# Storing the last two h2 tiles from ScalarE's queue, and making the token lists of the last batch ahead of its run counts

## The edit

The stores of h2 tiles 7 and 8 move from SyncE's queue to ScalarE's. SyncE's loop ends one step earlier. In ScalarE's program the copy of turned tile 7 (`h2_turned`) goes ahead of the square of tile 8, and the load of `g_post2` goes behind the copy of turned tile 8. In VectorE's program `slots_of` is split in two; for the last batch `lists_of` runs between the two parts.

```diff
--- before.py
+++ after.py
@@ -701,7 +701,7 @@
                     load_expert(6 - 2 * q)
                 if not looped and q == NQ - 1:
                     load_expert(1)
-                if looped or q >= 1:
+                if looped or 1 <= q < NQ - 1:
                     store_h2(q - 1, 1 - par, looped or q > 1)
                 if looped or q + 1 < NQ:
                     load_x(q + 1, 1 - par, looped)
@@ -726,7 +726,7 @@
                 load_down(n, n)
 
             load_x(0, 0, False)
-            run_steps(sp, w_step, 0, NQ + 1, 4, 8)
+            run_steps(sp, w_step, 0, NQ, 4, 8)
 
 
             sp.wait_ge(y_mm, NQ)
@@ -1155,6 +1155,11 @@
                 act.activation(h2[0:r, par, :], x2[0:r, bass.ds(q, 1), :].rearrange("p a d -> p (a d)"),
                                ACT.Square, accum_out=ss2[0:r, 2 + par:3 + par]).then_inc(sum2_made, 1)
 
+            def store_late_h2(q, par):
+
+                act.wait_ge(h2_made, q + 1)
+                act.dma_start(h2_dram[(q - 1) * P:q * P, :], h2[:, par, :]).then_inc(h2_out[par], 16)
+
             def h2_turned(q, par, looped):
                 cols = rows_of(q, looped)
                 act.wait_ge(h2_tr, q + 1)
@@ -1192,20 +1197,24 @@
 
                     act.dma_start(G2b[:, :], mod_dram[PRM:NC, R_G2 * D:(R_G2 + 1) * D].to_broadcast([P, D])
                                   ).then_inc(more_rows_in, 16)
+                if q == NQ:
+                    store_late_h2(NQ - 2, par)
                 if looped or 1 <= q <= NQ:
                     y_square(q - 1, 1 - par, looped or q > 1)
                 if looped or q + 1 < NQ:
                     m_high(q + 1, 1 - par, half + par, looped or True)
-                if not looped and q == NQ + 1:
-
-                    act.wait_ge(y_mm, NQ)
-                    act.dma_start(g_post2[:, :], g_post_ffn.to_broadcast([P, D])).then_inc(more_rows_in, 16)
-
+                if q == NQ:
                     h2_turned(q - 2, par, True)
                 if looped or 1 <= q <= NQ:
                     x2_square(q - 1, 1 - par, half - (1 - par), looped or q > 1)
-                if looped or 2 <= q <= NQ:
+                if looped or 2 <= q < NQ:
                     h2_turned(q - 2, par, looped or q > 2)
+                if q == NQ + 1:
+                    store_late_h2(NQ - 1, par)
+                    h2_turned(q - 2, par, True)
+
+                    act.wait_ge(y_mm, NQ)
+                    act.dma_start(g_post2[:, :], g_post_ffn.to_broadcast([P, D])).then_inc(more_rows_in, 16)
                 if q in EXP_STEP:
                     exps(EXP_STEP.index(q))
 
@@ -1655,6 +1664,10 @@
                 dve.tensor_tensor(oh_pos[:, :, :], iota_p[:, :].unsqueeze(1).to_broadcast([P, NB * 2, P]),
                                   pos[:, :, :].rearrange("p n k -> p (n k)").unsqueeze(2).to_broadcast([P, NB * 2, P]),
                                   ALU.is_equal).then_inc(oh_made, 1)
+
+            def runs_of(b):
+
+                q0 = BATCH[b][0]
                 link(dve.scalar_tensor_tensor(eid[:, :, :], gid[:, :].unsqueeze(2).to_broadcast([P, NB, 2]), float(EPG),
                                               ei[:, :, :], ALU.mult, ALU.add))
                 dve.scalar_tensor_tensor(lrow[:, q0:q0 + NB, :], pos[:, :, :], float(NE), eid[:, :, :],
@@ -1696,6 +1709,7 @@
             def w_step(q, par, half, looped):
                 if q in SLOT_STEP:
                     slots_of(SLOT_STEP.index(q))
+                    runs_of(SLOT_STEP.index(q))
                 if 1 <= q <= NQ:
                     residual(q - 1, 1 - par, half - (1 - par), q > 1)
                 if q in ROUTE_STEP:
@@ -1729,6 +1743,7 @@
                 w_step(q, q % 2, q // 2, False)
             slots_of(len(BATCH) - 1)
             lists_of()
+            runs_of(len(BATCH) - 1)
             weights_of(len(BATCH) - 1)
 
             dve.wait_ge(cnt_mm, 1)
```

## What the kernel has to compute

```python
x  = x + gt1 * rms_norm(y, g_post_mix)              # y = merged @ w_out
h2 = rms_norm(x, g_pre_ffn) * (1 + sc2) + sh2
# router: top-1 group of 4, then top-2 of the 8 experts in it
g_idx = argmax(h2 @ w_router_grp + b)
top_v, top_i = top_k((h2 @ w_router_exp + b)[group g_idx], 2)
combine = one_hot(expert_id) * softmax(top_v) * p_g
act = silu(h2 @ w_exp_gate[e]) * (h2 @ w_exp_up[e]) * combine
f = sum over e of act @ w_exp_down[e]               # 32 experts, D 1024, width 128
x = x + gt2 * rms_norm(f, g_post_ffn)
```

## Where the time went without the edit

| what | us |
|---|---|
| median of three runs | 946.92 |
| the profiled execution, its own time | 950.83 |
| the span of its profile | 949.2 |
| TensorE busy in the span | 844.3 |
| last product of the output projection ends (chain of waits) | 663.04 |
| first gather of token rows is issued (chain of waits) | 690.31 |
| first gate/up product of the expert stage (chain of waits) | 704.77 |
| last down product ends (chain of waits) | 891.78 |

### Its profile

How to read it: one execution, slowest core, us unless ns; L and a number is a source line. 1 busy time by engine, 2 the same in 40 slices (tenths; PEclk the granted TensorE clock), 3 DMA queues, 4 the chain that set the end, 5 groups by cost and what they waited for, 6 DMA issues and landing times. The chain is left out here.

```text
span 949.2 us, 13336 instructions
## 1 busy us (share of the span) xinstructions
PE 844.3 (89%) x5016; PEld 726.9 (77%) x5016; DVE 506.0 (53%) x646; ACT 337.3 (36%) x386; POOL 171.4 (18%) x258
## 2 busy tenths in 40 slices
PE   7999999999999999999999889999449999999500
PEld 3368889999999999999999658888448877787300
DVE  0377785483442515344251565566647666676286
ACT  2343322311331312312131413332236666767352
POOL 2023330000000000000000021100234444453132
PEclk9999999999999999999999999999559999999855
DMA  9802215703544151424315157443669999993284
GB/s 337 318 11 69 88 67 175 226 1 108 174 131 156 52 179 48 155 68 157 128 53 198 35 174 267 133 134 134 258 219 327 348 328 341 332 347 145 76 317 185
DMA packets 111132, 166.10 MB, mean 175 GB/s; under 512 B 11911, under 2 KB 83687, under 8 KB 110039
## 3 DMA queue, kind: packets, MB, share of 16 engines
q1 hardware_dynamic: 96471, 138.64, 42.3%
q0 software_dynamic: 10656, 21.53, 6.2%
q10 hardware_dynamic: 3960, 5.33, 1.7%
HBM read 147.94 MB, written 34.40 MB: 192 GB/s over the span
## 5 line engine op out<-in xcount | busy, mean ns | idle before, releaser
L1905 PE MATMUL PS<-hT_hi,w_hi 128*128 128x344 f32 x672 | 146.7, 327 | 0.0
L1905 PE MATMUL PS<-hT_lo,w_hi 128*128 128x344 f32 x672 | 142.7, 320 | 0.0
L1905 PE MATMUL PS<-hT_hi,w_lo 128*128 128x344 f32 x672 | 141.6, 319 | 0.0
L1905 PEld LDWEIGHTS PS<-hT_hi,w_hi 128*128 128x128 f32 x672 | 112.4, 188 | 3.4 <-issue 3.4
L1905 PEld LDWEIGHTS PS<-hT_lo,w_hi 128*128 128x128 f32 x672 | 113.6, 189 | 0.0
L1905 PEld LDWEIGHTS PS<-hT_hi,w_lo 128*128 128x128 f32 x672 | 111.9, 188 | 0.0
L1393 DVE TENSOR_TENSOR w_lo<-wraw,w_hi 128x1024 fp32r<-128x1024 f32 x28 | 34.2, 1221 | 85.0 <-ACT w_hi L1065 84.8
L2123 PE MATMUL PS<-wgu_hi,hgT_hi 128*128 128x256 f32 x256 | 75.9, 297 | 0.0
L1747 DVE TENSOR_TENSOR wgu_lo<-wgu,wgu_hi 128x2048 fp32r<-128x2048 f32 x32 | 73.3, 2290 | 0.8 <-ACT wgu_hi L1224 0.8
L2123 PE MATMUL PS<-wgu_hi,hgT_lo 128*128 128x256 f32 x256 | 73.2, 286 | 0.0
L2123 PE MATMUL PS<-wgu_lo,hgT_hi 128*128 128x256 f32 x256 | 73.1, 285 | 0.0
(11 more groups left out here) (249 smaller groups left out, 1477.7 us busy)
## 6 DMA issues: line engine op xcount, KB each, us to landing
ada_raw<-in_w_ada_dram SPq DMA_DIRECT2D x16, 1024.0 KB, 7.0
wgu<-in_w_exp_gate_dram SPq DMA_DIRECT2D x32, 512.0 KB, 5.4
wgu<-in_w_exp_up_dram SPq DMA_DIRECT2D x32, 512.0 KB, 12.0
wd<-in_w_exp_down_dram SPq DMA_DIRECT2D x32, 512.0 KB, 15.3
wraw<-in_w_in_dram SPq DMA_DIRECT2D x28, 512.0 KB, 6.8
adaV<-in_w_ada_dram SPq DMA_DIRECT2D x8, 1024.0 KB, 10.1
yg<-expert_outs SPq DMA_DIRECT2D x8, 1024.0 KB, 6.5
merged<-mg POOLq DMA_DIRECT2D x8, 516.0 KB, 3.0
```

The source lines that it names most:

```text
L1905: mm = pe.matmul(PS[:, REGION[region] + t, 0:THIRD], a[hslot][:, k, :], b[:, k, t * THIRD:(t + 1) * THIRD], start=(k == 0 and j == 0), sto ...
```

## Forecast, written ahead of the run

TensorE's expert stage, which starts when the first gathered rows land, was taken to set the end. Gains of 3.7, 1.1 and 0.2 us sum to 5.0 us, for a forecast of 941.9 us, range 938.5 to 945.5.

## Measured

The kernel needs nearly the same time, 0.31% less.

The changed kernel takes 945.57 us in the median of 20 runs (939.58 to 947.97), the kernel before 947.71 us in 20 runs beside them (944.75 to 952.28). The ratio of the two is 0.9969 with a 95% interval of 0.9955 to 0.9984: 2.9 us faster (0.0031 × 947.71), between 1.5 and 4.3 us. The plain medians differ by 2.1 us; the ratios in this document come with their intervals and are what is read. The profiled execution took 943.16 us with a span of 941.5 us.

A forecast was written before the change was run, and what follows sets the result against it.

The forecast's parts named there:

- Earlier loads leave the gather alone, 3.7 us: First gather: with loads of experts 3 to 7 through by about 686, it takes 4.3 us, not 8.03; 3.7 us gained.
- Tile 8 turned at once, 1.1 us: Chain ahead of the gather: with tile 7 copied earlier, its logits no longer hold up tile 8's turning; 1.1 us gained.
- lists ahead of the run counts, 0.2 us: From oh_pos to val: TensorE's small product, about 0.8 us, replaces 1.04 us of VectorE work; 0.2 us gained.
- The sum of 5.0 us: Total gain ahead of the expert stage: 3.7 us from the gather, 1.1 from turning tile 8, 0.2 from the lists.
- The expert steps shift as they are.: Expert stage: TensorE's 5.6 us steps move earlier unchanged, since loads from expert 8 on follow TensorE's progress.
- The other side: Last h2 store and g_post2 share engines with loads; about twelve gather/answer pairs stretched 0.5 us each would give 948 us.

## Looking back

### Why the prediction was right in its direction and too large in its size

**The main cause.** The kernel is 2.9 us faster (ratio 0.9969, interval 0.9955 to 0.9984). The larger cause in the traces is that the weights of experts 3 to 7 are loaded about 10 us earlier, counted from the end of the output projection, so that the first gather of token rows no longer shares the DMA engines with them: it takes 4.41 us where it took 8.03, at a DMA share of 0.36 instead of 1.01. When those loads alone were held back again by one wait, and the rest of the change kept, the gather took 7.25 us and the first gate/up product came 39.59 us after the end of the projection instead of 36.74. The smaller cause is the shorter chain ahead of the gather, 1.36 us.

In the times the two parts are not separated. With the loads held back the ratio was 0.9985 (0.9967 to 1.0003), with the stores moved alone it was 0.9984 (0.9964 to 1.0004): that looks like half of the gain each, but neither is clear of 1, and the two are not ranked.

**Earlier loads leave the gather alone, 3.7 us.** The mechanism was right, and in the same pair of profiles so was the size (8.03 - 4.41). But the prediction took the one gather of its profile, 8.03 us, as the usual one. In the three profiles of kernels that have the old code up to there it took 8.03, 7.17 and 7.31 us, and 4.41, 4.59 and 4.43 with the change: 3.0 us on average (7.50 - 4.48). About 0.65 us of that is not the loads at all but VectorE (1.84 us of issue against 1.19), which the prediction did not see. So this term of the sum was too large by about 0.7 us, and it is the only term that was.

**Tile 8 turned at once, 1.1 us; lists ahead of the run counts, 0.2 us.** Right: the gather is issued 25.91 us after the projection's end in all four profiles with the whole of this part and 27.25 to 27.27 in the four without, 1.35 us. The turning of tile 8 begins 9.80 us after the end of the projection (674.68 - 664.88) instead of the 10.99 that the chain before shows (674.03 - 663.04); it takes 1.99 us instead of 1.80, so 1.0 us is left of it. From the end of oh_pos to val it is 0.58 us (688.51 - 687.93) instead of 1.04, where the prediction had 0.8.

**The sum of 5.0 us.** Ahead of the first product the profiles give 4.4 us (41.19 us on average over three, 36.81 over three). The measured gain is 2.9 us. The median of 945.57 lies just above the edge of the range (945.5), and the ratio applied to the 946.92 us that the prediction started from gives 944.0. A gain of 0.31% also falls among the outcomes within 0.5%, which the prediction held less likely (0.43) than a gain of over 0.5% (0.52).

**"The expert steps shift as they are."** The traces do not bear this step out, though what that costs the gain is not shown. The stage of 32 steps does not have a fixed length to be shifted: it took 187.01 us in the profile before and 182.96 in the one after, and 180.7 and 179.9 when each answer wrote 16 rows instead of 128, which also made both kernels about 6 us faster (ratios 0.9940 against 1, and 0.9902 against 0.9969). GpSimd's queue alternates gather and answer, and the index buffer of a gather must wait for an old answer. When GpSimd is behind, it issues gather and answer back to back and each step takes about 6 us instead of 5.59 (718.37 - 712.78 in the chain after). The chain of waits before has one answer for two steps there:

```profile
766.30 8.98 DMA expert_outs<-ysb,idx
...
778.72 9.34 DMA expert_outs<-ysb,idx
...
790.75 8.71 DMA expert_outs<-ysb,idx
```

GpSimd's timeline in the kernel before, where it falls behind, and VectorE's beside it:

```profile
729.12 1.41 POOL L947 DMA_INDIRECT expert_outs<-ysb,idx  x1 [2.06 <-ACT ysb L1238]
732.07 0.18 POOL L935 COPY idx<-lst 128x2 uint32 x1 [1.54 <-DMA expert_outs<-ysb,idx]
733.14 2.99 POOL L940 DMA_INDIRECT hg<-h,idx  x1 [0.88 <-POOL idx L935]
736.43 1.02 POOL L947 DMA_INDIRECT expert_outs<-ysb,idx  x1 [0.30 <-issue]
```

```profile
732.93 2.29 DVE L1747 TENSOR_TENSOR wgu_lo<-wgu,wgu_hi 128x2048 fp32r<-128x2048 f32 x1
```

The wait for an answer (1.54 us) pushes the gather's issue into VectorE's 2.29 us subtraction, and the issue takes 2.99 us. From there the answer goes out without waiting for ScalarE. In the profile after, this happens 35 us later:

```profile
767.11 0.18 POOL L935 COPY idx<-lst 128x2 uint32 x1 [1.44 <-DMA expert_outs<-ysb,idx]
768.18 3.11 POOL L940 DMA_INDIRECT hg<-h,idx  x1 [0.88 <-POOL idx L935]
771.59 1.01 POOL L947 DMA_INDIRECT expert_outs<-ysb,idx  x1 [0.30 <-issue]
```

```profile
768.08 2.29 DVE L1762 TENSOR_TENSOR wgu_lo<-wgu,wgu_hi 128x2048 fp32r<-128x2048 f32 x1
```

The link between the subtraction and the start of the slow stretch is read from such rows; no run took the subtraction away. The start goes with the loads in the profiles: in the three kernels with late loads and full answers the first answer issued back to back comes at 734.32 to 738.44 us and the stage takes 186.9 to 187.3 us; in the three with early loads it comes at 761.89, at 771.59 or not at all, and the stage takes 183.8, 183.0 and 181.1 us. If every execution behaved so, the change would give about 9 us (4.99 ahead of the first product and 4.05 in the stage, in the first pair) and not 2.9. The profiled executions with late loads took 948.81 to 951.93 us and those with early loads 941.50 to 944.57, so such profiles show single executions and not the usual difference.

**The other side.** The store of the last h2 tile, on ScalarE's queue with fifteen loads already on SyncE's, landed as fast as before, and the slower load of g_post2 (9.4 us instead of 3.8) does not stand on the chain of waits. A stretching of gather and answer pairs by the earlier start does not show in the profiles, where the stage is shorter after the change; that it happens in other executions is not excluded by the times.

**What stays open.** Between the 4.4 us ahead of the first product and the 2.9 us measured lie 1.5 us, with the interval's end at 4.3. Whether the expert stage gives them back was tested twice by relieving it in both kernels, once of load bytes and once of answer bytes: the gains were 3.3 and 3.6 us, with intervals too wide to separate them from 2.9 or 4.4. It was not settled.

The end of the projection is no place for them. It stands at 663.04, 665.63 and 661.16 us in the three profiles with the old code and at 664.88, 664.79 and 665.23 in the three with the new, a scatter as large as what is sought. But from the turning of the first h2 tile (575.20 us before, 577.04 after) to the end of the projection it is 87.84 us in all eight profiles, so the moved stores do not lengthen the projection, and the scatter arises ahead of it, in lines that the change leaves alone.

### What to carry to other kernels

A store that waits for the last result, in front of independent loads on one in-order queue, delays the loads by its wait. Moved to another queue it landed here as fast as before, and the gain is what the loads collided with later. Size such a gain by several executions of the transfer in question and not by the one in the profile. A stage paced by a ring of gathers and answers can have more than one length, as this one (180 to 187 us), and gains of a few microseconds ahead of it need many runs to be seen.

### What the runs showed of the hardware

A store on one queue does not stand behind what another queue has outstanding. Transfers between 655 and 700 us of the changed kernel (KB each, median us to landing):

```profile
h<-h2buf ACTq DMA_DIRECT2D x2, 512.0 KB, 2.6
g_post<-in_g_post_ffn_dram ACTq DMA_DIRECT2D x1, 512.0 KB, 9.4
```

The h2 stores landed in 2.6 to 3.1 us, with the same median of 2.6 for the last two as before, though the second was issued when the loads filled the engines; the broadcast load of g_post2 behind it took 9.4 us where it had taken 3.8. The Trainium skill, page "DMA: Bandwidth & Descriptors", section "Queues, rings and completion order", has each DMA engine take turns between the queues it has work for (under "Arbitration"); the quick store agrees with that, and the 9.4 us show that taking turns does not make every transfer quick.

GpSimd's issue of an indirect transfer took 1.01 us alone, and 1.84, 2.99 and 3.11 us when VectorE was already in a float32 operation with two SBUF inputs. These three issues end 0.9 to 1.1 us behind that operation, about the length of an issue alone. One that began within 0.01 us of a subtraction (738.53 us in the kernel before) took 1.03. GpSimd's small copies of indices were held in the same way, as at 745.31 in the kernel before:

```profile
745.31 1.13 POOL L935 COPY idx<-lst 128x2 uint32 x1 [3.57 <-DMA expert_outs<-ysb,idx]
```

```profile
744.11 2.29 DVE L1747 TENSOR_TENSOR wgu_lo<-wgu,wgu_hi 128x2048 fp32r<-128x2048 f32 x1
```

The copy, elsewhere 0.18 us, ends at 746.44, just behind the end of the subtraction at 746.40. The Trainium skill, page "SBUF — State Buffer", section "SBUF: two separate sides", describes a port pair that these two engines share and that one of them holds for its whole instruction; these rows agree with it.
